# A two-layer streaming encoder step: half of the post-norm multiplies on GpSimd instead of VectorE

**Trace summary.** The page is one execution under the profiler, slowest core; times in us unless marked ns, Lnnn a source line. Parts: engine busy times, 40 slices in busy tenths (PEclk is TensorE's granted clock), DMA queues, the critical chain, the costliest instruction groups (busy, mean ns, idle before and its releaser), DMA issues.

```text
span 2684.1 us, 55341 instructions
## 1 busy us (share of the span) xinstructions
PE 2665.3 (99%) x19774; PEld 2642.2 (98%) x19774; DVE 1762.4 (66%) x2908; ACT 1303.7 (49%) x2181; POOL 405.2 (15%) x792
## 2 busy tenths in 40 slices
PE   9999999999999999999999999999999999999999
PEld 9999999999999999999999999999999999999998
DVE  7888888848776534676645865548666535666644
ACT  6565666545444333444444566545444433444443
POOL 2111111101322100222200000002322101222200
PEclk9999999999999999999999999999999999999999
DMA  6444444444545555444555422344545555545553
GB/s 239 141 140 138 143 137 132 138 168 131 176 163 165 162 165 167 164 165 163 163 166 169 141 90 90 118 157 142 172 159 169 162 165 163 170 157 168 162 165 121
DMA packets 123105, 413.60 MB, mean 154 GB/s; under 512 B 13904, under 2 KB 20208, under 8 KB 123024
## 3 DMA queue, kind: packets, MB, share of 16 engines
q1 hardware_dynamic: 114912, 406.37, 47.0%
q10 hardware_dynamic: 7056, 3.21, 0.4%
q0 software_dynamic: 1056, 2.92, 0.3%
HBM read 406.97 MB, written 5.48 MB: 154 GB/s over the span
## 4 chain that ended last, share of the span: by engine, by line
PE 94%; DVE 4%; ACT 1%; issue 1%; DMA 0%; DVEq 0%; ACTq 0%; SPq 0%
PE bank L248 30%; PE bank L250 29%; PE bank L249 29%; DVE w_lo L242 1%; DVE Y L1195 1%; DVE X L1201 1%; DVE h_lo L1181 1%; PE bank L1756 1%; PE bank L828 1%; DVE Y L1215 1%; PE bank L789 0%; PE bank L796 0%; PE bank L829 0%; ACT w_hi L235 0%; PE bank L1761 0%
## 5 line engine op out<-in xcount | busy, mean ns | idle before, releaser
L248 PE MATMUL bank<-h_hi,w_hi 128*128 128x288 f32 (+1 forms) x4208 | 1262.7, 300 | 10.2 <-DVE h_lo L1181 7.4
L242 DVE TENSOR_TENSOR w_lo<-raw,w_hi 128x1024 fp32r<-128x1024 f32 (+1 forms) x784 | 952.3, 1225 | 452.7 <-ACT w_hi L235 452.3
L249 PE MATMUL bank<-h_lo,w_hi 128*128 128x288 f32 (+1 forms) x4208 | 1248.9, 297 | 0.0
L250 PE MATMUL bank<-h_hi,w_lo 128*128 128x288 f32 (+1 forms) x4208 | 1245.5, 296 | 0.0
L235 ACT ACTIVATE w_hi<-raw 128x1024 fp32r<-128x1024 f32 (+1 forms) x784 | 805.9, 1037 | 848.2 <-PE bank L250 839.6
L248 PEld LDWEIGHTS bank<-h_hi,w_hi 128*128 128x128 f32 x4208 | 789.5, 188 | 16.6 <-DVE h_lo L1181 9.9
L250 PEld LDWEIGHTS bank<-h_hi,w_lo 128*128 128x128 f32 x4208 | 792.8, 188 | 0.2
L249 PEld LDWEIGHTS bank<-h_lo,w_hi 128*128 128x128 f32 x4208 | 790.9, 188 | 0.6
L1370 POOL TENSOR_TENSOR ext<-yt,small 128x256 f32<-128x256 f32 x176 | 213.2, 1211 | 1502.2 <-ACT yt L1256 1033.9
L248 PE MATMUL bank<-g_hi,w_hi 128*128 128x288 f32 x1408 | 416.8, 296 | 0.0
L249 PE MATMUL bank<-g_lo,w_hi 128*128 128x288 f32 x1408 | 415.4, 295 | 0.0
(11 more groups left out here) (266 smaller groups left out, 2102.2 us busy)
## 6 DMA issues: line engine op xcount, KB each, us to landing
raw<-in_w_fi SPq DMA_DIRECT2D x352, 512.0 KB, 4.0
raw<-in_w_hi_in SPq DMA_DIRECT2D x128, 512.0 KB, 4.0
raw<-in_w_fo SPq DMA_DIRECT2D x128, 512.0 KB, 3.5
raw<-in_w_fo SPq DMA_DIRECT2D x64, 384.0 KB, 3.4
raw<-in_w_ho SPq DMA_DIRECT2D x32, 512.0 KB, 4.1
raw<-in_w_mo SPq DMA_DIRECT2D x32, 512.0 KB, 3.9
raw<-in_w_down SPq DMA_DIRECT2D x18, 512.0 KB, 4.4
raw<-in_w_ukv SPq DMA_DIRECT2D x16, 512.0 KB, 3.7
```

Of the source, the lines that this page charges most:

```text
L242: dve.tensor_tensor(lo, raw[:, ch.slot, 0:ch.units * P], hi.bitcast(F32), ALU.subtract).then_inc(lo_done, 1)
L248: pe.matmul(out, top[:, w], rhs_hi, start=start, stop=False)
L249: pe.matmul(out, top[:, w], rhs_lo, start=False, stop=False)
L250: return pe.matmul(out, rest[:, w], rhs_hi, start=False, stop=stop)
```

**Old kernel.**

| | before |
|---|---|
| time, median of 3 runs | 2686.69 us (2686.28 to 2686.72) |
| span of the profiled execution | 2684.1 us |
| TensorE matmul busy | 2665.3 us (99%) |
| VectorE busy | 1762.4 us (66%) |
| ScalarE busy | 1303.7 us (49%) |
| GpSimd busy | 405.2 us (15%) |
| granted TensorE clock | tenth 9 (90% or more) in all 40 slices |
| DMA | 413.60 MB, mean 154 GB/s |

**Reference program.**

```python
def rms_norm(x, w):
    xf = x.astype(F32)
    y = xf * lax.rsqrt(jnp.mean(xf * xf, axis=-1, keepdims=True) + EPS)
    return (y * w.astype(F32)).astype(x.dtype)
...
    for layer in range(DEPTH):
        h = rms_norm(x, norm_w[layer, 0])
        m = mixer(h)
        x = x + rms_norm(m, norm_w[layer, 1])
        f, buf = conv_ffn(rms_norm(x, norm_w[layer, 2]), ...)
        x = x + rms_norm(f, norm_w[layer, 3])
```

**Modification.** In the three norms that go on into a next stage, GpSimd multiplies rows 4, 5 and 8 to 13 of Y by RSA, one row at a time, as soon as RSA is there. VectorE multiplies the other eight rows as before, and for the eight it waits for GpSimd's semaphore and only adds. The counts of `y_scaled` follow. The last norm is as it was.

```diff
+        POOL_ROWS = [4, 5, 8, 9, 10, 11, 12, 13]
+        rows_scaled = sem("rows_scaled")
...
         def scaled_rows(pe, rows, scaled):
-            pe.wait_ge(y_scaled, KT * 3 + scaled)
+            pe.wait_ge(y_scaled, (KT - len(POOL_ROWS)) * 3 + scaled)
...
+        def norm_pool(pool, s):
+
+            pool.wait_ge(n_rstd, stat[s, "post"] + 1)
+            for k in POOL_ROWS:
+                pool.tensor_tensor(Y[:, k, :], Y[:, k, :], RSA, ALU.mult).then_inc(rows_scaled, 1)
+
         def norm_dve(dve, s):
...
-                dve.tensor_tensor(Y[:, rows, :], Y[:, rows, :], RSA.unsqueeze(1).to_broadcast([P, n, T]), ALU.mult)\
-                    .then_inc(y_scaled, n)
-                done += n
-                if not pre and k0 < BANK_ROWS:
-                    continue
-                dve.wait_ge(y_scaled, KT * (s - 1) + done)
+                if pre and k0 in POOL_ROWS:
+                    dve.wait_ge(rows_scaled, len(POOL_ROWS) * (s - 1) + POOL_ROWS.index(k0 + n - 1) + 1)
+                else:
+                    dve.tensor_tensor(Y[:, rows, :], Y[:, rows, :], RSA.unsqueeze(1).to_broadcast([P, n, T]), ALU.mult)\
+                        .then_inc(y_scaled, n)
+                    done += n
+                    if not pre and k0 < BANK_ROWS:
+                        continue
+                    dve.wait_ge(y_scaled, (KT - len(POOL_ROWS)) * (s - 1) + done)
                 dve.tensor_tensor(X[:, rows, :], X[:, rows, :], Y[:, rows, :], ALU.add).then_inc(x_ready, n)
...
                 if layer == 1:
 
+                    norm_pool(pool, 2)
                     pool.wait_ge(x_summed, 3 * SUMS)
...
                     if half == 0:
+                        norm_pool(pool, 2 * layer + 1)
                         pool.wait_ge(n_rstd, stat[2 * layer + 1, "pre"] + 1)
```

**Outcome.** New time over old: 1.003, so close to no change.

With the change the kernel takes 2694.42 us (median of 7 runs, 2693.57 to 2695.57) against 2686.46 us before on the same chip: 8.0 us more, a ratio of 1.003 (95% interval 1.002 to 1.004).

The account below looks back on a forecast made before the run. It took TensorE, 99% busy and fed row by row, as the bound, with 7.4 us of waits for low halves. Losses of 3.1 + 3.1 + 3.8 = +10 us gave 2696.7 us, shaded to 2696, range 2689 to 2702.

Parts of the forecast that it names:

- That two such instructions delay each other: Where VectorE's two-operand work meets a GpSimd multiply, one waits: g_lo took 0.99 us, against 0.45 us alone.
- The charge of 0.54 us an instruction: VectorE loses 0.54 us for each added GpSimd multiply in a norm, estimated at 0.6 us with 288 columns.
- That all eight fall ahead of row 2's low half: GpSimd's eight multiplies start with VectorE's first, making row 2's low half 4.4 to 4.8 us later before savings.
- The gain of two multiplies ahead of row 6: Two double-row multiplies of 0.75 us leave VectorE ahead of row 6's low half, bounding the gain at about 1.5 us a norm.
- Nothing behind gives it back: After the late low halves no loss is recovered, as TensorE is 99% busy; no separate size given.
- the list of waits (7.4 us for low halves): TensorE's waits for low halves over the run, 7.4 us together, are all that a faster norm can return.
- That the norm before the latent projection loses more: Its loss is row 2's +3.8 us, against row 6's +3.1 us elsewhere, as TensorE has more to do per row.
- The forecast's sum of +10 us: Over the three norms, 3.1 + 3.1 + 3.8 us slower, giving 2696.7 us.

**Why the prediction was right: contention outweighs the saved multiplies.**

The main cause: **while GpSimd multiplies, each two-operand instruction of VectorE is held up by it.** A norm is worked off in rows (a row is 128 of the 2048 features), and TensorE can take a row of the next stage when VectorE has made its low half. In each of the three norms the first eight VectorE instructions are 0.4 to 0.6 us longer (a one-row multiply 1.04 us for 0.45 us), 4.2 us together, and they lie ahead of the rows that TensorE waits for. The same eight multiplies by GpSimd on unrelated tiles, with VectorE's work untouched, cost 12.8 us of the whole kernel; GpSimd memsets over nearly the same stretch, 24 a norm, cost nothing (2686.53 against 2686.45 us). VectorE's saving alone, with the eight rows multiplied by nobody, gave 7.4 us back. The change measured +8.0 us. That is 2.6 us more than 12.8 - 7.4, and most of that is TensorE's slower clock: it cost 2.15 us in the change and nothing beside the unrelated multiplies.

The Trainium skill says the same on its page "SBUF — State Buffer", section "Who interferes with whom": a VectorE instruction with two SBUF inputs contends with a GpSimd instruction that reads SBUF, not with one that only writes, and one blocks while the other works. The traces agree on which pairs collide (1.04 for 0.45 us beside multiplies, 0.45 us beside memsets). They do not bear out that one blocks for the whole of the other's instruction: a GpSimd multiply of 288 columns takes 0.81 us elsewhere in the kernel before (16 of them), so whole turns of 0.81 us and 0.45 us would need about 1.2 us a pair, while GpSimd's multiplies on unrelated tiles started every 0.97 us beside one-row VectorE instructions. GpSimd's durations are rough in the profile, so this is an estimate.

Point by point:

- **That two such instructions delay each other, read from one pair in the feed-forward stage (0.99 us for 0.45 us, beside a GpSimd multiply of 0.80 us): right.** The charge of 0.54 us an instruction, raised to 0.6 us for 288 columns, was near: eight cost 4.2 us, not 4.4 to 4.8 us. The increase is 0.59 us for a multiply, 0.53 us for a low half and 0.4 to 0.5 us for an add, so the raise for the width was not needed.
- **That all eight fall ahead of row 2's low half: right.** The two engines took turns, one instruction each: in the norm after the first mixer GpSimd was done at 625.86 us, just ahead of the ninth VectorE instruction at 626.10 us.
- **The gain of two multiplies ahead of row 6 (the last row that TensorE waited for in two of the three norms), taken as 1.5 us: 1.7 us.** A multiply and the add that needs it start 0.86 us apart; the duration of 0.75 us leaves out the gap. Row 6's low half came 2.5 us later (4.2 - 1.7). In a run of the change with more dummy matmuls on TensorE, which held its clock at full speed, TensorE took row 6 2.8 us later than before the change (2.7 us in the second norm), where 3.1 us was forecast.
- **"Nothing behind gives it back": wrong.** Before the change TensorE also waited, in each norm, for the sum of squares that the next norm needs; its list of waits has 1.0 us of it in all. VectorE makes up time in the later rows, and that wait is gone. With the clock held at full speed the three norms lost 6.3 us together, though row 6 alone would make 2.8 + 2.7 + 2.8 = 8.3 us, so 2.0 us came back. The list shows less than a wait costs. In the first norm before the change it gives 0.29 us for the sum of squares, but the two matmuls around that wait start 0.59 us apart where neighbours start 0.13 us apart, and the next matmul behind the one that waited for row 6 starts 0.24 us after it: (0.59 - 0.13) + (0.24 - 0.13) = 0.57 us, and 0.56 us came back there. Nor was the list of waits (7.4 us for low halves) a bound on what a faster norm can return: VectorE's saving alone returned 7.4 us while 4.2 us of those waits stayed.
- **The clock was left out.** TensorE now idles 2.75 us ahead of row 0 and 1.6 to 2.4 us ahead of row 1. In these idle stretches or right behind the first the granted clock falls to 0.50, and TensorE works at that for 3 to 6 us behind row 1. Filling most of the idle with more dummy matmuls kept it at 1.00 and took 2.15 us off the change's time. The Trainium skill's page "TensorE: Matmul & The Clock Gate", section "What's actually happening", gives the two states as 1.2 and 2.4 GHz; the 0.50 and 1.00 of the trace are these.
- **That the norm before the latent projection loses more (3.8 us against 3.1) because TensorE has more to do per row: right in direction, wrong in reason.** That norm did lose most, 3.64 us against 2.71 and 2.06. But TensorE's rows there are like the others: with the clock held at full speed two rows took 1.69 us there and 1.70 us in the first norm. Its short list of waits, which suggested the reason, came from the clock, which was at 0.50 there from 1480 to 1482 us even before the change. After the change the clock was down for about 6.8 us in every norm, but in that norm 5.8 us of it fell behind row 1, where TensorE works nearly without a gap, against 3.8 and 3.1 us in the others. With the clock held at full speed the norms lose nearly the same: 2.23, 2.19 and 1.87 us.

The sum as the runs have it: 8.3 us at row 6, less 2.0 us given back, plus 2.1 us of clock, 8.4 us by the traces; the clocked times say 8.0 us. The forecast's sum of +10 us had the rows too late by 1.7 us in all; the two terms that it left out cancelled each other, which was luck.

What stays open: whether eight multiplies that start later, ahead of nothing that TensorE waits for, would leave a gain. It was not tried. Nor does any run separate the reading of a GpSimd multiply from the rest of its work: the memsets show only that writes and semaphore increments are harmless.

**What to carry to other kernels.**

Moving elementwise work from VectorE to an idle GpSimd was not free here, where both read their operands from SBUF at the same time: look in the trace for one place where such a pair already meets, take the increase per instruction, and count how many fall ahead of the first consumer. The idle time that a late start makes on TensorE can cost twice, as the wait itself and as the slower clock behind it, though the clock costs something only where TensorE's own work then ends last (2.15 us in the change, nothing beside the unrelated multiplies); the windows view shows the clock that the page averages away. And a saving that comes late in a stage still counts if something later waits for the same engine.

**What the runs showed of the hardware that was not expected.**

- GpSimd writes alone do not disturb VectorE: 24 memsets of 0.34 us over VectorE's first 6 us left a multiply at 0.45 us. (The prediction did not use this; it was expected before the memsets ran.)
- The increase hardly depends on the length of the VectorE instruction: +0.59 us on 0.45 us and +0.60 us on 0.75 us for a multiply, +0.48 us on 0.46 us and +0.41 us on 0.76 us for an add. That looks like a wait for a turn, not like a shared rate.
- The turns seem to overlap in part: VectorE's first eight instructions take 4.1 us alone (617.38 to 621.48 us before the change) and eight GpSimd multiplies an estimated 6.2 to 6.5 us (up to 8 x 0.81), over 10 us one behind the other, and together they were done in 8.3 us.
- Two idle stretches of TensorE, neither above 2.8 us, with six matmuls between them, were followed by 3 to 6 us of matmuls at half clock in all three norms. Before the change, idle stretches of at most 0.9 us left the clock at 1.00 in the first and the third norm, while in the second the clock was at 0.50 from 1480 to 1482 us, behind two such stretches of 0.84 and 0.90 us.
